# The down weights of an expert loop on ScalarE's DMA queue

## The chip, the cores and the metric

One core of a Trainium2 chip runs the whole kernel. The metric is the time of one execution on the device in microseconds. Its engines are TensorE (PE), VectorE (DVE), ScalarE (ACT), GpSimd (POOL) and SyncE (SP); each runs its own list of instructions in order, and they wait for one another through semaphores. SyncE and ScalarE put out DMAs into a hardware queue each, GpSimd into a software queue. All queues are served by the core's 16 DMA engines.

## The reference

One layer of a decoder for 1024 prompt rows and 64 sample rows, all in float32: a projection, sliding-window attention and a convolution module, an output projection, cross-attention, and then a mixture of experts in which this change lies. Of the last, what is computed is

```
t = rmsnorm(x)                               # 1088 rows of 1024
gsel = argmax(t @ w_rg + b_rg)               # one of 4 groups, 8 experts each
top_v, top_i = top_k(expert logits of that group, 2)
gate = softmax(top_v) * softmax(group logits)[gsel]
a = t @ w_gate[e]; b = t @ w_up[e]           # 1024 x 256 each
y += (silu(a) * b * gate) @ w_down[e]        # 256 x 1024
x += y
```

Each row goes through 2 of 32 experts. Gate, up and down weights of one expert are 1 MiB each.

## The kernel before

The expert loop has NB = 28 steps. Each step works on 128 gathered rows. The first 24 steps serve the 32 experts in eight groups of four: a group has three steps; in each of them 96 rows belong to an expert of the step's own, and 32 rows to the group's fourth expert. So in each of these steps two experts' weights are needed, and the loads of four experts (12 MiB) belong to three steps. The last four steps take what didn't fit, each with one expert whose number is known only at run time. Whatever is left after them runs in a dynamic loop at the end, which the change doesn't touch.

Weights lie in four slots of on-chip memory (WGU for gate and up, WD for down). `weight_plan` decides which expert goes to which slot: FREED[n] names the experts whose slots come free with step n, being one for n = 0, 1, 3, 4, 6, 7, ..., two for n = 2, 5, 8, ... up to 23, and none for 24 to 27; these are 32 in all. The first four experts are loaded ahead of the loop.

TensorE's step n (line 1209) is in this order: the gate and up product of step n+1 (L1194), two transposes of step n's activations (L1223), eight transposes of step n+2's gathered rows (L1181), the down product of step n (L1201, two halves). Ahead of a gate and up product it waits for that step's gate and up loads, ahead of a down product for the down loads, through a counting semaphore for each slot.

ScalarE's step n (line 1532) is: Silu of the gate half, after gate and up product n; the copy of the transposed activations; the copy of the first half of the down product into the output buffer YB, which there are two of. VectorE multiplies (L2088), combines rows of earlier outputs (L2098), scales the next transposed rows (L2084) and copies the second half of the down product (L2118). GpSimd gathers rows: z (L706) for the expert products and y (L715) for combining.

SyncE's queue carries all loads and stores of the loop. Its step n (line 620): when gate and up product n+1 is done, load gate and up for FREED[n+1]; when both halves of YB are ready, store the 128 rows (0.5 MiB); then load the down weights for FREED[n]:

```
                if n + 1 < NB and FREED[n + 1]:
                    sp.wait_ge(M["gu_done"], n + 2)
                    for w in FREED[n + 1]:
                        load_gate_up(sp, expert_id(w), WSLOT[w])
                store_y(n)
                for w in FREED[n]:
                    load_down(sp, expert_id(w), WSLOT[w])
```

`load_down` (L416) issues one DMA of 1 MiB, `load_gate_up` two (L411, L412). `expert_id` gives the number of an expert, a constant for the 32, and for the last four a value that is read from on-chip memory into a register of the engine.

Of the kernel before, what the change touches and what calls it, by code (L numbers as in the profile page):

```python
# [18 lines left out]
NE, FE = 32, 256  # L19
# [62 lines left out]
def rows_of(s):  # L82
    return NS if s == 0 else 128


def weight_plan():
    need = []
    for q in range(NE // 4):
        need += [("e", 4 * q + 3)] + [("e", 4 * q + r) for r in range(3)]
    need += [("o", k) for k in range(STATIC_OVER)]  # L90
    uses = {}
    for n in range(NR):
        uses[n] = [("e", 4 * (n // 3) + n % 3), ("e", 4 * (n // 3) + 3)]
    for k in range(STATIC_OVER):
        uses[NR + k] = [("o", k)]
    last = {w: n for n, ws in uses.items() for w in ws}
    slot, count, landed, freed = {}, [0] * 4, {}, {}

    def place(w, u):
        slot[w] = u  # L100
        count[u] += 1
        landed[w] = count[u]

    for u in range(4):
        place(need[u], u)
    rest = need[4:]
    for n in range(NB):
        freed[n] = []
        for w in uses[n]:
            if last[w] == n and rest:  # L110
                freed[n].append(rest[0])
                place(rest.pop(0), slot[w])
    return need, uses, slot, landed, freed, count


NEED, USES, WSLOT, LANDED, FREED, LOADS = weight_plan()


def build(nc, i, o):
# [7 lines left out]
    with ctx:  # L127
        def sb(name, cols, dt=f32, rows=128):
            return ctx.enter_context(nc.sbuf_tensor(name, [rows, cols], dt))
# [23 lines left out]
        eid_i = sb("eid_i", OVER + 1, i32)  # L153
# [133 lines left out]
        def tok_rows(t, s):  # L287

            return t[SEQ:NTOK, :] if s == 0 else t[(s - 1) * 128:s * 128, :]
# [114 lines left out]
        def expert_rows(name, e, c):  # L404

            rows = i[name][0, e] if isinstance(e, int) else i[name][0, bass.ds(e, 1)].rearrange("o a b -> (o a) b")
            return rows.rearrange("(p c) n -> p c n", c=c)

        def load_gate_up(eng, e, u):

            eng.dma_start(WGU[u][:, 0], expert_rows("w_exp_gate", e, DC)).then_inc(wgu_in[u], 16)  # L411
            eng.dma_start(WGU[u][:, 1], expert_rows("w_exp_up", e, DC)).then_inc(wgu_in[u], 16)  # L412

        def load_down(eng, e, u):

            eng.dma_start(WD[u], expert_rows("w_exp_down", e, 2)).then_inc(wdn_in[u], 16)  # L416
# [28 lines left out]
        def _(sp):  # L445
# [54 lines left out]
            for it in range(NT + 2):  # L500
                s1, s3 = it, it - 2
                if s3 >= 0:
                    sp.wait_ge(M["x1_ready"], 2 * s3 + 2)
                    k = (s3 + 2) % 4
                    sp.dma_start(tok_rows(x1_d, s3), XR[k][0:rows_of(s3), :]).then_inc(x1_out[k], 16)
                if 2 <= it + 2 < NT:
                    k = it % 4
# [49 lines left out]
            for it in range(NT + 2):  # L557
# [10 lines left out]
                if 2 <= it + 2 < NT:  # L568
                    k = (it + 2) % 4
# [30 lines left out]
            def store_y(n):  # L600
                sp.wait_ge(M["yb_readyA"], n + 1)
                sp.wait_ge(M["yb_readyD"], n + 1)
                g = min(n // PER_PASS, PASSES - 1)
                sp.dma_start(y_d[g][(n - PER_PASS * g) * 128:(n - PER_PASS * g + 1) * 128, :], YB[n % 2]).then_inc(y_out[n % 2], 16)

            over_e = {}

            def expert_id(w):

                kind, k = w  # L610
                if kind == "e":
                    return k
                if k not in over_e:
                    over_e[k] = sp.value_load(eid_i[0:1, k:k + 1], min_val=0, max_val=NE - 1)
                return over_e[k]
# [4 lines left out]
            for n in range(NB):  # L620
                if n == OVER_AT + 2:
                    sp.wait_ge(M["over_ready"], 1)
                    for s in range(5):
                        sp.dma_start(XS[s][0:rows_of(s), :], tok_rows(x2_d, s)).then_inc(M["xs_in"], 16)
                if n + 1 < NB and FREED[n + 1]:
                    sp.wait_ge(M["gu_done"], n + 2)
                    for w in FREED[n + 1]:
                        load_gate_up(sp, expert_id(w), WSLOT[w])
                store_y(n)
                for w in FREED[n]:  # L630
                    load_down(sp, expert_id(w), WSLOT[w])

            total = sp.value_load(eid_i[0:1, OVER:OVER + 1], min_val=0, max_val=OVER)
            with sp.Fori(1, OVER - STATIC_OVER + 1) as n:
                with sp.If(total > n):
                    e = sp.value_load(eid_i[0:1, bass.ds(n + (STATIC_OVER - 1), 1)], min_val=0, max_val=NE - 1)
# [643 lines left out]
        def _(act):  # L1280
# [251 lines left out]
            def expert_step(n):  # L1532
                p = n % 2
                act.wait_ge(M["gu_done"], n + 1)
                act.activation(EB[p], B[2 + p][:, 0:FE], ACT.Silu).then_inc(M["gu_exp"], 1)
                act.wait_ge(M["at_done"], n + 1)
                act.activation(AT[p], B[4 + p][:, 0:256].rearrange("p (c t) -> p c t", c=2), ACT.Copy).then_inc(M["at_ready"], 1)  # L1537

                if n >= 2:
                    act.wait_ge(y_out[p], (n // 2) * 16)  # L1540
                act.wait_ge(M["dn_done"], n * 2 + 1)
                act.activation(YB[p][:, 0:512], B[6][:, :], ACT.Copy).then_inc(M["yb_readyA"], 1)
            for n in range(NB):
                expert_step(n)
            total = act.value_load(eid_i[0:1, OVER:OVER + 1], min_val=0, max_val=OVER)
# [622 lines left out]
```

## Time and profile before

| | us |
|---|---|
| median of 3 runs | 1443.98 (1442.05 to 1446.92) |
| the profiled execution | 1444.55 |
| its span, first to last instruction | 1442.7 |
| TensorE busy in it | 1267.9 (88%) |
| VectorE busy | 769.1 (53%) |
| ScalarE busy | 308.6 (21%) |
| GpSimd busy | 123.2 (9%) |
| moved by DMA | 238.27 MB, mean 165 GB/s |

Busy time is an average over stages with different limits. The page cuts the span into 40 slices of 36 us, with a digit for the busy tenths of each; the expert loop runs from slice 29 to 39. Each view of the trace (windows, chain, timeline, one line's page) is cut out of the same execution. "idle before" names what ended the idle time; "issue" there means that nothing in the profile shows it.

### The profile page before, as it was taken

The page shows a single profiled execution, that of the slowest core. Times are in us where ns is not written, and L with a number is a line of the kernel's source. Part 1 is how long each engine was busy: PE and PEld are TensorE (multiplying, and loading weights), DVE is VectorE, ACT ScalarE, POOL GpSimd, SP SyncE. Part 2 cuts the span into 40 slices and gives each one's busy share as a digit, 9 for nine tenths or more (in the row PEclk, how much of TensorE's full clock was granted, in tenths as well). Part 3 has the DMA queues.
Part 4 walks back from the last instruction along what each step waited for, and adds up shares of the span by engine and source line. Part 5 has one row for each costly group of instructions (what it writes and reads, how often), then busy time and mean ns, then how long its engine had stood idle before and what let it go on. Part 6 is the DMA issues. An engine that isn't in the chain of part 4 may idle for free.

```text
span 1442.7 us, 17786 instructions
## 1 busy us (share of the span) xinstructions
PE 1267.9 (88%) x6455; PEld 642.7 (45%) x6455; DVE 769.1 (53%) x2207; ACT 308.6 (21%) x866; POOL 123.2 (9%) x171
## 2 busy tenths in 40 slices
PE   7988999999999767788999999997589999898980
PEld 3434545555455333443555656565333433233430
DVE  1118799999999892322444445543344234434416
ACT  1133344534453421120111111111001010110110
POOL 0000000000000001000000000000000032132105
PEclk9998899999999978898999999998599999999995
DMA  8796000300000032352005110002399999999916
GB/s 328 257 333 209 0 23 1 146 30 26 5 30 15 13 132 111 139 215 104 19 34 219 44 44 15 15 15 88 129 344 375 360 413 418 419 412 416 401 77 229
DMA packets 68320, 238.27 MB, mean 165 GB/s; under 512 B 14112, under 2 KB 28358, under 8 KB 54387
## 3 DMA queue, kind: packets, MB, share of 16 engines
q1 hardware_dynamic: 56235, 217.20, 39.2%
q0 software_dynamic: 11424, 17.85, 3.6%
q10 hardware_dynamic: 576, 2.10, 0.4%
q8 instruction: 52, 0.85, 0.2%
q14 instruction: 33, 0.27, 0.1%
HBM read 216.27 MB, written 45.77 MB: 182 GB/s over the span
## 4 chain that ended last, share of the span: by engine, by line
PE 57%; DVE 22%; DMA 7%; issue 5%; ACT 4%; SPq 4%; POOL 0%; DVEq 0%; ACTq 0%; POOLq 0%
DVE W L1645 12%; PE bank L1194 11%; PE bank L775 11%; PE bank L1147 9%; PE bank L1201 7%; DMA W<-in_w_exp_down 3%; PE bank L976 3%; SPq L496 3%; PE bank L1125 2%; PE bank L802 2%; PE bank L1085 2%; PE bank L818 2%; PE bank L1181 2%; DVE G L1589 1%; DVE W L1692 1%
## 5 line engine op out<-in xcount | busy, mean ns | idle before, releaser
L775 PE MATMUL bank<-W,G 128*128 128x512 f32 (+3 forms) x864 | 353.9, 566 | 4.3 <-DVE G L1589 3.5
L1645 DVE SCALAR_TENSOR_TENSOR W<-W,dwT 128x128 f32<-128x128 f32 (+1 forms) x1080 | 280.0, 336 | 0.0
L775 PEld LDWEIGHTS bank<-W,G 128*128 128x128 f32 (+1 forms) x864 | 158.7, 187 | 176.1 <-issue 169.8
L1194 PE MATMUL bank<-W 128*32 128x512 f32 (+1 forms) x1600 | 204.9, 612 | 16.4 <-issue 14.7
L976 PE MATMUL bank<-W 128*128 128x512 f32 (+1 forms) x288 | 129.0, 607 | 11.6 <-ACT W L1439 6.8
L1194 PEld LDWEIGHTS bank<-W 128*32 128x32 f32 (+1 forms) x1600 | 63.9, 116 | 152.9 <-issue 150.5
L1147 PE MATMUL bank<-W 128*128 128x512 f32 (+1 forms) x288 | 128.1, 598 | 0.8 <-DVE W L1913 0.6
L1201 PE MATMUL bank<-W 128*32 128x512 f32 (+1 forms) x800 | 107.4, 617 | 2.4 <-DMA W<-in_w_exp_down 1.5
L2084 DVE TENSOR_TENSOR W<-bank,cvec 128x512 f32<-128x512 f32 x56 | 36.2, 686 | 131.7 <-PE bank L1181 131.6
L976 PEld LDWEIGHTS bank<-W 128*128 128x128 f32 (+1 forms) x288 | 53.6, 189 | 80.7 <-issue 80.4
L664 POOL TENSOR_SCALAR st<-st 128x1 f32<-128x1 f32 (+3 forms) x41 | 8.1, 197 | 953.0 <-DVE st L1728 475.9
L1147 PEld LDWEIGHTS bank<-W 128*128 128x128 f32 (+1 forms) x288 | 51.9, 185 | 64.4 <-issue 64.3
L2098 DVE SCALAR_TENSOR_TENSOR G<-W,dwT,G 128x1024 f32<-128x1024 f32 (+1 forms) x54 | 69.0, 1278 | 19.1 <-issue 9.9
L2118 DVE COPY W<-bank 128x512 f32<-128x512 f32 x28 | 19.4, 691 | 99.5 <-PE bank L1201 99.5
L1537 ACT ACTIVATE W<-bank 128x256 f32<-128x256 f32 x28 | 10.8, 385 | 244.5 <-PE bank L1223 244.5
L715 POOL DMA_INDIRECT W<-y_scratch,rows_i x54 | 55.6, 1029 | 76.1 <-DMA y_scratch<-W 59.8
L1201 PEld LDWEIGHTS bank<-W 128*32 128x32 f32 (+1 forms) x800 | 29.8, 116 | 59.5 <-issue 58.0
L706 POOL DMA_INDIRECT W<-z_scratch,idx_i x28 | 28.0, 1000 | 264.4 <-PE bank L1181 244.7
L1474 ACT ACTIVATE W<-G 128x1024 f32<-128x1024 f32 (+1 forms) x9 | 9.5, 1058 | 150.9 <-DVE G L1972 150.9
L1373 ACT ACTIVATE W<-W,st 128x256 f32<-128x256 f32 (+2 forms) x68 | 32.5, 479 | 42.0 <-DVE st L1707 42.0
L1917 DVE TENSOR_REDUCE st<-bank 128x2 f32<-128x512 f32 x16 | 11.1, 692 | 53.3 <-PE bank L1085 53.3
L770 PE MATMUL bank<-cst,G 128*128 128x128 f32 (+1 forms) x160 | 23.3, 294 | 15.5 <-DVE G L1582 10.9
(294 smaller groups left out, 1383.6 us busy)
## 6 DMA issues: line engine op xcount, KB each, us to landing
W<-in_w_exp_gate SPq DMA_DIRECT2D x36, 1024.0 KB, 11.0
W<-in_w_exp_up SPq DMA_DIRECT2D x36, 1024.0 KB, 16.2
W<-in_w_exp_down SPq DMA_DIRECT2D x36, 1024.0 KB, 15.5
y_scratch<-W SPq DMA_DIRECT2D x28, 512.0 KB
y_scratch<-LG SPq DMA_DIRECT2D x1, 11264.0 KB
W<-in_cache_mem_k SPq DMA_DIRECT2D x8, 1024.0 KB, 5.5
W<-in_cache_mem_v SPq DMA_DIRECT2D x8, 1024.0 KB, 7.8
W<-in_w_in SPq DMA_DIRECT2D x4, 1792.0 KB, 24.3
```

Source lines behind the costliest of these rows:

```text
L496: sp.dma_start(o["swa_k_s"][0, :, 0:128 - DEC_T], i["cache_swa_k"][0, :, DEC_T:128]).then_inc(M["moved_out"], 16)
L715: pool.indirect_dma_start(out=CY[q % CRING][0:rows_of(s), :], out_offset=None, in_=y_d[g], in_offset=bass.IndirectOffsetOnAxis(ap=rows_i[0 ...
L775: mm = pe.matmul(bank[0:rows, at:at + hi - lo], HT[:, c, 0:rows], w[:, c, lo:hi], start=(c == 0), stop=(c == DC - 1))
L802: mm = pe.matmul(B[2 + half][:, :], HT[:, c, :], w_mk[:, c, 512 * half:512 * half + 512], start=(c == 0), stop=(c == DC - 1))
L976: mm = pe.matmul(B[half][0:n3, :], lhs, w_out[:, c, 512 * half:512 * half + 512], start=(c == 0), stop=(c == 7))
L1147: mm = pe.matmul(B[2 + half][0:n2, :], OT2[:, c, 0:n2], w_mo[:, c, 512 * half:512 * half + 512], start=(c == 0), stop=(c == DC - 1))
L1194: mm = pe.matmul(B[2 + par][lo:hi, :], HG[par][:, c, lo:hi], WGU[u][:, :, c, :], start=(c == 0), stop=(c == DC - 1), skip_group_check=True)
L1201: mm = pe.matmul(B[6 + half][lo:hi, :], AT[par][:, c, lo:hi], WD[u][:, c, 512 * half:512 * half + 512], start=(c == 0), stop=(c == 1), ski ...
L1373: act.activation(sh, sh, ACT.Exp, bias=st[:, 50 + h:51 + h], scale=SCALE, accum_out=st[:, 58 + h:59 + h]).then_inc(M["s_exp"], 2 if s2 == ...
L1645: dve.scalar_tensor_tensor(y, src, w, y, ALU.mult, ALU.add).then_inc(M["conv_tap"], 1)
L2084: dve.tensor_tensor(buf[:, 4 * half:4 * half + 4, :], B[half][:, :].rearrange("p (c t) -> p c t", c=4), gain(V_FFN + 4 * half, 4), ALU.mul ...
L2098: dve.scalar_tensor_tensor(XS[s][0:n, :], CY[q % CRING][0:n, :], gm[0:n, at:at + 1], XS[s][0:n, :], ALU.mult, ALU.add).then_inc(M["cy_used ...
```

## The change

The down loads of FREED[n] are taken out of SyncE's step and put at the end of ScalarE's step n. ScalarE first waits for the second half of down product n, the last reader of the slots. It gets an `expert_id` of its own, which waits until the numbers of the last four experts are there. The loads ahead of the loop and in the dynamic loop stay where they are.

```diff
--- before.py
+++ after.py
@@ -627,8 +627,6 @@
                     for w in FREED[n + 1]:
                         load_gate_up(sp, expert_id(w), WSLOT[w])
                 store_y(n)
-                for w in FREED[n]:
-                    load_down(sp, expert_id(w), WSLOT[w])
 
             total = sp.value_load(eid_i[0:1, OVER:OVER + 1], min_val=0, max_val=OVER)
             with sp.Fori(1, OVER - STATIC_OVER + 1) as n:
@@ -1540,6 +1538,23 @@
                     act.wait_ge(y_out[p], (n // 2) * 16)
                 act.wait_ge(M["dn_done"], n * 2 + 1)
                 act.activation(YB[p][:, 0:512], B[6][:, :], ACT.Copy).then_inc(M["yb_readyA"], 1)
+                if FREED[n]:
+                    act.wait_ge(M["dn_done"], n * 2 + 2)
+                for w in FREED[n]:
+                    load_down(act, expert_id(w), WSLOT[w])
+
+            over_e = {}
+
+            def expert_id(w):
+
+                kind, k = w
+                if kind == "e":
+                    return k
+                if k not in over_e:
+                    act.wait_ge(M["over_ready"], 1)
+                    over_e[k] = act.value_load(eid_i[0:1, k:k + 1], min_val=0, max_val=NE - 1)
+                return over_e[k]
+
             for n in range(NB):
                 expert_step(n)
             total = act.value_load(eid_i[0:1, OVER:OVER + 1], min_val=0, max_val=OVER)
```

## Rows read from the trace of the kernel before

**Rows 1.** The page, busy tenths in 40 slices of the whole span.

```profile
PE   7988999999999767788999999997589999898980
DMA  8796000300000032352005110002399999999916
```

**Rows 2.** Windows of the expert stage: length, engines' busy us, PEclk, DMA share, GB/s.

```profile
1128.00:1131.50 3.50, 3.50 (x32) 0.91 (x28) 1.58 (x7) 0.00 (x0) 0.00 (x0) 0.88 0.43 180
1140.00:1320.00 180.00, 163.88 (x1438) 57.62 (x1434) 67.14 (x81) 16.84 (x41) 43.06 (x43) 0.96 1.02 412
1360.00:1400.00 40.00, 37.69 (x118) 17.32 (x111) 7.40 (x12) 5.03 (x12) 0.17 (x1) 0.98 0.40 159
```

**Rows 3.** The chain of waits, 1180 to 1330: start us, us, what.

```profile
1189.21 25.80 DMA W<-in_w_exp_down
...
1230.58 4.83 issue
...
1273.24 19.68 DMA W<-in_w_exp_down
...
1308.49 4.99 issue
```

**Rows 4.** Timeline of TensorE: start us, us, instructions, idle before.

```profile
1152.72 7.05 PE L1194 MATMUL bank<-W 128*32 128x512 f32 x64
...
1164.39 7.05 PE L1194 MATMUL bank<-W 128*32 128x512 f32 x64
...
1192.58 9.30 PE L1194 MATMUL bank<-W 128*32 128x512 f32 x64 [4.64 <-issue]
...
1293.17 3.64 PE L1201 MATMUL bank<-W 128*32 128x512 f32 x32 [1.01 <-DMA W<-in_w_exp_down]
...
1304.85 3.64 PE L1201 MATMUL bank<-W 128*32 128x512 f32 x32
1313.48 8.60 PE L1194 MATMUL bank<-W 128*32 128x512 f32 x64 [4.99 <-issue]
```

**Rows 5.** Timeline of SyncE's issues in the last critical group.

```profile
1285.69 0.91 SPq L416 DMA_DIRECT2D W<-in_w_exp_down  x2
1290.98 0.33 SPq L411 DMA_DIRECT2D W<-in_w_exp_gate  x1
...
1298.09 0.43 SPq L416 DMA_DIRECT2D W<-in_w_exp_down  x1
...
1309.78 0.43 SPq L416 DMA_DIRECT2D W<-in_w_exp_down  x1
```

**Rows 6.** Line L416, the loads issued at 1231.85 and at 1309.78.

```profile
DMA to landing us min/median/max: 22.9/22.9/22.9
...
DMA to landing us min/median/max: 22.3/22.3/22.3
```

**Rows 7.** L447; ScalarE's L1313 issued at 43.4 and 74.0; two windows.

```profile
DMA to landing us min/median/max: 2.2/2.2/2.2
...
DMA to landing us min/median/max: 11.4/11.4/11.4
...
DMA to landing us min/median/max: 9.5/9.5/9.5
...
43.00:52.00 9.00, 7.89 (x28) 4.07 (x27) 1.89 (x3) 0.65 (x2) 0.00 (x0) 1.00 1.01 418
76.00:84.00 8.00, 7.84 (x21) 2.85 (x22) 1.03 (x3) 1.33 (x2) 0.00 (x0) 1.00 1.02 348
```

**Rows 8.** ScalarE, VectorE and TensorE beside a down product; all issues of L416.

```profile
1295.70 0.38 ACT L1535 ACTIVATE W<-bank 128x256 f32<-128x256 f32 x1
...
1297.54 0.62 DVE L2088 TENSOR_TENSOR W<-bank,W 128x256 f32<-128x256 f32 x1
...
1303.61 0.44 PE L1223 MATMUL bank<-cst,W 128*128 128x128 f32 x2
...
L416 SPq DMA_DIRECT2D W<-in_w_exp_down x33: 378/433/1107, 1012.6 to 1364.3; - x33
```

## The prediction

> **What bounds the kernel now.** I read the page first, then the expert stage (from about 1035 us on) by windows, the chain of waits, TensorE's timeline, SyncE's issues and the landings of the down loads. [rows 1] show DMA at nine tenths or more from slice 30 to 38, in which TensorE is busy too: two resources compete there. [rows 2] say which: between 1140 and 1320 us the DMA engines are 102% busy at 412 GB/s, and TensorE is busy for 163.88 of 180 us. From 1360 us on DMA is only 40% busy. The weights therefore limit a stretch that ends before 1360 us, and TensorE limits what follows.
>
> Undisturbed, one expert step is 11.67 us, from one gate and up product to the next (1152.72 to 1164.39) [rows 4]. In the chain TensorE stands idle 4.83 us at 1230.58 and 4.99 us at 1308.49 before such a product [rows 3], and 4.64 us at 1187.9 [rows 4]; "issue" is the label, but what the code waits for there is the gate and up load of an expert that is needed two steps after its slot was freed. Its place in the queue decides, so I number the gate and up products: the three stalls are before products 12, 15 and 21, that is once for most groups of four experts. The chain's two long DMA pieces, down loads of 25.80 and 19.68 us [rows 3], hide under TensorE's work but for 0.2 to 1 us each; they serve me as clock marks for the queue.
>
> **How the queue is ordered before.** All weights and stores go through SyncE's queue in the order of issue. Per group of three steps that is 12 MiB of weights and three stores of 0.5 MiB, 13.5 MiB. Marks that are one group apart: the down load issued at 1189.21 landed at 1215.01, the one of 1231.85 at 1254.75, that of 1273.24 at 1292.92, that of 1309.78 at 1332.1 [rows 3, 6]. The differences, 39.7, 38.2 and 39.2 us, divided by 13.5 MiB give 2.94, 2.83 and 2.90 us for each MiB, the gathers of GpSimd that run beside it included. I take 2.9.
>
> Now the last stall, before product 21 [rows 4, 5]. Expert 28's gate and up loads were issued at 1290.98 and had landed when the product started at 1313.48. Issued after them, so served after them, were the down load of expert 31 (1298.09) and that of expert 28 (1309.78). Product 21 needs neither: both are for down product 21, which comes after gate product 22.
>
> **The change, part by part.**
>
> (a) *Order of the weights.* In a queue of their own the down loads no longer stand behind the gate and up loads that were issued before them, and these must share the engines with them. Up to 1308.49 us the down load of expert 31 has some 10 us to be served: at half of the rate its MiB takes 2 x 2.9 = 5.8 us. It gets ahead of expert 28's pair, +2.9 us. Expert 28's down load is issued as soon as down product 19 ends (1304.85 + 3.64 = 1308.49 [rows 4]), when the pair still lacks 4.99 + 2.9 - 1.1 (part b) = 6.8 us of transfer. At equal turns 1 MiB is through in 5.8 us, before the pair: +2.9 us again. The sum is +5.8 us for the start of product 21. Bounds: none of it, if the ACT queue gets little, up to two MiB at 3.15 us (6.5 MiB passed between 1292.92 and 1313.4), 6.3 us. These +5.8 us don't add up over the groups: the engines are never idle between 1140 and 1320 [rows 2], so what counts at product 21 is how many bytes were served before it, and only these two MiB are new. The stalls before products 12 and 15 grow by the same shift, once, and the distance between them stays.
>
> How equal are the turns? The trace of before has ScalarE's queue beside a full SyncE queue twice [rows 7]. At 43.0 us it put out 1 MiB of stores, which took 0.4 + 11.4 = 11.8 us; less 2.2 us, what a small load takes to land (my deduction, from the first load of 128 KB [rows 7]), this is 109 GB/s of 418, 26%. At 73.6 us the same took 0.4 + 9.5 = 9.9 us, less 2.2 us 136 GB/s of 348, 39%; here both queues had rows of 4 KB, while in the first case those of the SyncE queue were longer. Gate, up and down loads have rows of 8 KB alike, so I take the second case or better. At 39% of 412 GB/s a MiB takes 6.5 us, and the argument above still holds (6.5 is under 6.8). The break-even is where the down loads only just keep up: 4 MiB of 13.5, 30%.
>
> The Trainium skill (DMA: Bandwidth & Descriptors, Queues, rings and completion order) says that each DMA engine takes turns between the queues for which it has work, a packet at a time. By it the down loads get half, and the sum would be the +5.8 us. The trace agrees with it only in its second case, by 39%.
>
> (b) *Earlier issue.* ScalarE issues right after the second half of the down product, SyncE after VectorE's copy (0.69 us) and the store's issue; from 1308.49 to 1309.78 this is 1.3 us, some 1.1 us earlier with the semaphore's way. It is worth something only where the engines were idle. The last such gap is 1128.0 to 1131.5 us, 43% busy [rows 2], and it ends as down loads are issued. So -1.1 us for everything after it; bounds 0 and -1.3.
>
> (c) *ScalarE.* 33 loads less the first one of the stage, so 32, move to it, with one wait for the second half of each down product. Behind the wait in its order stand Silu of the next step, then the copy of the transposed activations. Silu ran at 1295.70 [rows 8], before the down product's end (1293.17 + 3.64 = 1296.81 [rows 4]); now it follows the issue. An issue costs 0.43 us in the median and 1.11 at most [rows 8], two in each third step. So VectorE's product L2088 (1297.54 [rows 8]) starts some 0.5 us later for two loads, and its result is wanted by the transposes at 1303.61. Cover 1303.61 - 1298.16 = 5.4 us: costs nothing. What VectorE has behind it (the combining of rows, the scaling of the next step's transposed rows) slips by the same 0.5 us, for work that is due a gate product (7.05 us) later. For the last four loads the expert's number must be read too; SyncE's own gap for it was some 1.1 us, so two such loads hold ScalarE 3.1 us, under 5.4. Cost 0, but if an issue took over 2.7 us, each pair would reach the path.
>
> (d) *SyncE* loses 32 issues. It waits for TensorE or VectorE before nearly all that it issues, so 0.
>
> (e) *The waits on down loads* (0.2 to 1 us after the 25.80 and 19.68 us pieces) go. As the bytes bound the stretch, the time comes back in the next gate stall: 0.
>
> (f) *Clock.* After a stall product 12 took 9.30 us and product 21 8.60, against 7.05 [rows 4]. A stall twice as long will bring it rather to the first: +0.6 us for the last one (bounds 0 and 2.3, the whole difference again). After product 21 nothing stalls on weights in the trace of before, and 5 us more leave the remaining loads their cover, for DMA has 60% spare from 1360 us on.
>
> Sum: 5.8 - 1.1 + 0.6 = +5.3 us. The profiled execution took 1444.55 us (span 1442.7), 0.57 over the median of 1443.98. So 1449.85 for it, and 1449.3 as a median.
>
> **The rivals.**
>
> *B, the order at the gate hardly changes.* If ScalarE's queue gets about the 30% that the down loads need, they land about where they did: from -1.1 us to one MiB, +1.8, so 1443 to 1446, best value 1444.3. For it: 26% and 39% lie around 30%. Against: equal rows. The Trainium skill has a sentence near this in DMA: Bandwidth & Descriptors (Issuing engines are not separate DMA queues): starting DMAs from several engines only saves the time of issuing, as all run on the same engines. By it the change is worth (b) and (d), -1.1 us; the full engines of [rows 2] agree in that no rate can be gained.
>
> *C, faster.* If ScalarE's queue gets under 30%, its backlog grows, and the gate loads overtake it. Of the four down loads of a group one is issued before the critical pair and needed after product 21 (the second of the pair of 1285.69 [rows 5]): its 1 MiB, 2.9 us, falls from in front, with (b) 1.1 us, and the shorter stall spares some 0.5 us of clock: -4.5 us, 1439.5. From about 25% on down it would starve the down loads that are needed at once, and lose this again. For it: the 26%. Against: the window is narrow.
>
> *D, ScalarE is held up.* If an issue on ScalarE beside a deep queue takes 3.5 us rather than 0.43, a pair and Silu need, with Silu's 0.38 and the product's 0.62, some 8.2 us of a cover of 6.8 (from 1296.81 to the transposes at 1303.61): 1.4 us for each of 8 pairs, beside A's cost, 1449.3 + 11 less the half that falls into stalls: 1455. [rows 8] with 1.11 us at most speak against.
>
> **How the numbers follow.** A (two MiB get ahead) 0.55, its own range 1445 to 1453: lower end if only one gets ahead (1446.4) and the pair loses no clock, upper with 6.3 us and 2.3 us of clock (1451.5) and a new short wait. B 0.17, C 0.18, D 0.10. What counts as no change is 0.3% either way, 4.3 us, and A's +5.3 lies close to it: of A 0.39 is slower, 0.16 within. B is within. Of C 0.13 faster, 0.05 within. D slower. Together faster 0.13, same 0.38, slower 0.49. The range reaches from C's value, 1439.8, to short of D, 1454.5.
>
> **What would show it.** Right: down loads land in 5 to 9 us instead of 15 to 26; the gate and up loads' landings grow; the stalls before products 12 and 21 are some 10 us, and product 21 starts 5 us later; DMA still full from 1140 to 1320 us; from product 22 on all as before, shifted. (c) is right if the transposes L1223 never wait for L2088 after 1100 us. Wrong: gate stalls that shrink (C), down loads that still take 15 us or more (B), or pairs of issues of several us on ScalarE (D). The whole is wrong if the engines' rate changes with three queues at work, which I count on nowhere.

## The result, and the profile after

The changed kernel takes 1454.26 us (median of 13 runs, 1450.74 to 1457.87). The kernel before takes 1449.05 us (13 runs, 1442.05 to 1452.08; the three that stood ahead of the prediction are among them, and their median of 1443.98 was a low sample). The medians differ by 5.2 us. The ratio of the runs is 1.0045, with an interval of 1.003 to 1.006: 6.5 us slower, between 4 and 9. Slower was forecast, by 5.3 us. The sum is near, but two of its terms were wrong, and one wait that was put at nothing became TensorE's largest in the stage.

Windows of the changed kernel (length, busy us of the engines, PEclk, DMA share, GB/s), to be laid beside [rows 2]:

```profile
1140.00:1320.00 180.00, 162.31 (x1417) 55.34 (x1413) 64.33 (x78) 17.73 (x39) 44.07 (x43) 0.97 1.00 403
1360.00:1400.00 40.00, 39.53 (x140) 18.36 (x139) 10.06 (x14) 4.26 (x10) 1.63 (x1) 1.00 0.40 153
```

The stretch is still bound by DMA: 403 GB/s on average for 412. The one-queue kernel e2 below has 404 there, so a difference of this size comes without ScalarE's queue too.

TensorE's timeline in the changed kernel; L1192 is the gate and up product (L1194 before), L1199 the down product, L2099 VectorE's scaling of the next rows (L2084 before):

```profile
1191.33 7.08 PE L1192 MATMUL bank<-W 128*32 128x512 f32 x64 [2.01 <-DVE W L2099]
...
1219.95 7.08 PE L1192 MATMUL bank<-W 128*32 128x512 f32 x64 [3.59 <-DVE W L2099]
...
1234.12 8.77 PE L1192 MATMUL bank<-W 128*32 128x512 f32 x64 [2.29 <-DVE W L2099]
...
1261.75 8.77 PE L1192 MATMUL bank<-W 128*32 128x512 f32 x64 [2.00 <-DVE W L2099]
...
1306.73 3.64 PE L1199 MATMUL bank<-W 128*32 128x512 f32 x32
1313.11 8.77 PE L1192 MATMUL bank<-W 128*32 128x512 f32 x64 [2.74 <-issue]
...
1354.14 8.83 PE L1192 MATMUL bank<-W 128*128 128x512 f32 x16 [3.68 <-DVE W L2099]
```

These answer to [rows 4]. Products 12, 15 and 21 still start late (1191.33, 1234.12, 1313.11), but before 12 and 15 the wait isn't for weights any more. VectorE is what TensorE waits for last, and it also stops products that had no wait before: 14, 17 and 24 (1219.95, 1261.75, 1354.14). The waits of the whole stage, 1040 to 1410 us, say it in sums (who waited for whom: us in total, times, longest). First the kernel before, then the changed one:

```profile
PE bank L1194 <- issue: 14.7, 4, 5.0
...
DVE G L2098 <- DMA W<-y_scratch,rows_i: 5.0, 4, 2.4
...
PE bank L1194 <- DVE W L2084: 0.9, 1, 0.9
```

```profile
DVE G L2113 <- DMA W<-y_scratch,rows_i: 71.5, 30, 4.6
...
PE bank L1192 <- DVE W L2099: 14.9, 8, 3.7
...
PE bank L1192 <- issue: 4.7, 3, 2.7
```

VectorE's waits for gathered rows grew from 5.0 us to 71.5 us, and of that 14.9 us reached TensorE. The gates' waits for weights ("issue") did not grow, as had been forecast; they shrank from 14.7 to 4.7 us. Before product 21 both waits stand one behind the other, as the chain shows:

```profile
1311.16 0.69 DVE W L2099
1311.86 1.26 issue
```

Of the 2.74 us, TensorE waited 1.48 for VectorE's scaling and only the last 1.26 for the weights alone.

From the first gate and up product (1035.69 us before, 1033.08 after) the start of product 12 came after 156.9 us before and 158.2 after, product 21 after 277.8 and 280.0, product 24 after 314.5 and 321.1, and the end of the last down product after 368.2 and 374.8. So the loop lost 6.6 us, of which 2.2 by product 21, and 4.4 between 21 and 24, where nothing had been forecast to stall. Idle time of TensorE makes up 5.4 of them (28.2 us for 22.8), and 1.2 are slower products (busy for 346.6 us, before 345.4).

The two spans differ by 7.7 us, more than the loop. The rest lies outside it: the loop began 2.6 us earlier, and the end behind it took 42.5 us for 38.8. VectorE's line there, before and after (in its code the dynamic loop, with nothing to do in it, stands in this gap):

```profile
1414.58 15.15 DVE L2098 SCALAR_TENSOR_TENSOR G<-W,dwT,G 64x1024 f32<-64x1024 f32 x11 [9.90 <-issue]
```

```profile
1422.00 10.99 DVE L2113 SCALAR_TENSOR_TENSOR G<-W,dwT,G 64x1024 f32<-64x1024 f32 x8 [13.35 <-issue]
```

9.90 us against 13.35: in all eleven experiments below, with either queue, it is 13.3 to 13.8 us. So the profiled execution of before was 3.5 us fast at a place that the change doesn't touch. This is a good part of why it lay 4.5 us under the median of its kind, and a reason not to read 3 us out of a single pair of traces.

### The profile page after: what moved, and what is told of

Same layout as the page of the kernel before. It is cut to its first block, busy times and chain, and to the rows that moved or that the text cites. A ratio compares the mean times of both kernels' runs of the same rounds, so it can differ in the third digit from the quotient of the medians.

```text
span 1450.4 us, 17807 instructions
## 1 busy us (share of the span) xinstructions
PE 1266.7 (87%) x6455; PEld 639.2 (44%) x6455; DVE 770.6 (53%) x2207; ACT 311.0 (21%) x866; POOL 125.3 (9%) x171
## 4 chain that ended last, share of the span: by engine, by line
PE 48%; DVE 23%; DMA 13%; issue 5%; SPq 5%; ACT 4%; POOL 1%; DVEq 0%; POOLq 0%; ACTq 0%
DVE W L1660 12%; PE bank L773 10%; PE bank L1145 9%; PE bank L1192 8%; DMA W<-y_scratch,rows_i 8%; PE bank L1199 4%; PE bank L974 3%; SPq L496 3%; PE bank L1123 2%; PE bank L1083 2%; DMA y_scratch<-W 2%; PE bank L816 1%; DVE G L1604 1%; DMA W<-in_w_mv 1%; DVE W L1707 1%
## 5 line engine op out<-in xcount | busy, mean ns | idle before, releaser
L1192 PE MATMUL bank<-W 128*32 128x512 f32 (+1 forms) x1600 | 206.7, 614 | 20.3 <-DVE W L2099 15.7
L1192 PEld LDWEIGHTS bank<-W 128*32 128x32 f32 (+1 forms) x1600 | 63.3, 116 | 160.2 <-issue 136.7
L1199 PE MATMUL bank<-W 128*32 128x512 f32 (+1 forms) x800 | 105.5, 615 | 3.9 <-ACT W L1535 3.9
L2099 DVE TENSOR_TENSOR W<-bank,cvec 128x512 f32<-128x512 f32 x56 | 36.2, 685 | 88.1 <-PE bank L1179 88.0
L2133 DVE COPY W<-bank 128x512 f32<-128x512 f32 x28 | 19.3, 689 | 69.6 <-PE bank L1199 69.6
L1199 PEld LDWEIGHTS bank<-W 128*32 128x32 f32 (+1 forms) x800 | 28.7, 116 | 60.2 <-issue 55.5
L1535 ACT ACTIVATE W<-bank 128x256 f32<-128x256 f32 x28 | 10.7, 383 | 204.3 <-PE bank L1221 194.4
L1123 PE MATMUL bank<-W,G 128*128 128x128 f32 x256 | 33.1, 292 | 4.2 <-DVE W L1943 4.2
## 6 DMA issues: line engine op xcount, KB each, us to landing
W<-in_w_in SPq DMA_DIRECT2D x4, 1792.0 KB, 25.7
```

The source lines that it names most:

```text
L1123: mm = pe.matmul(B[6 + c // 4][:, (c % 4) * 128:(c % 4) * 128 + 128], MV[:, mt, c * 128:(c + 1) * 128], PT2[:, mt, c // 2, :], start=(mt = ...
L1192: mm = pe.matmul(B[2 + par][lo:hi, :], HG[par][:, c, lo:hi], WGU[u][:, :, c, :], start=(c == 0), stop=(c == DC - 1), skip_group_check=True)
L1199: mm = pe.matmul(B[6 + half][lo:hi, :], AT[par][:, c, lo:hi], WD[u][:, c, 512 * half:512 * half + 512], start=(c == 0), stop=(c == 1), ski ...
L2099: dve.tensor_tensor(buf[:, 4 * half:4 * half + 4, :], B[half][:, :].rearrange("p (c t) -> p c t", c=4), gain(V_FFN + 4 * half, 4), ALU.mul ...
```

## The experiments

The runs of one kernel scatter over some 10 us (1441.6 to 1453.7 for before), so the verdicts rest on the ratios to the kernel before with their intervals; the loop's length, from the first gate and up product to the end of the last down product, is that of one profiled execution each, and so is TensorE's idle time in it. The clock is TensorE's mean granted clock of a whole execution, as the median of the kernel's runs.

| kernel | combining | down loads | median us (runs) | ratio to before | loop us | idle us | clock |
|---|---|---|---|---|---|---|---|
| before | first | SyncE | 1448.4 to 1449.1 | 1 | 368.2 | 22.8 | 0.937 |
| after | first | ScalarE | 1454.26 (13) | 1.0045 (1.003 to 1.006) | 374.8 | 28.2 | 0.938 |
| e1 | last | ScalarE | 1451.70 (12) | 1.0029 (1.0013 to 1.0045) | 370.5 | 25.0 | 0.936 |
| e2 | last | SyncE | 1446.48 (12) | 0.9986 (0.9972 to 1.0001) | 369.9 | 23.0 | 0.938 |
| e3 | behind the loop | ScalarE | 1486.06 (4) | 1.0266 (1.0241 to 1.0292) | 353.0 | 13.9 | 0.923 |
| e5 | behind the loop | SyncE | 1480.78 (4) | 1.0219 (1.0192 to 1.0245) | 353.6 | 14.6 | 0.926 |
| e4 | first | SyncE, ahead of gate and up | 1469.36 (4) | 1.0133 (1.0104 to 1.0162) | 390.6 | 41.2 | 0.931 |
| e6 | first | SyncE, ScalarE only waits | 1447.34 (12) | 0.9994 (0.998 to 1.0008) | 367.2 | 20.8 | 0.936 |
| e7 | last | ScalarE, single ones a step later | 1447.71 (12) | 1.0000 (0.9987 to 1.0013) | 366.5 | 27.1 | 0.938 |
| e8 | last | pairs ScalarE, single ones SyncE | 1452.65 (12) | 1.0038 (1.0021 to 1.0055) | 373.0 | 29.8 | 0.935 |
| e9 | first | as e7 | 1454.10 (12) | 1.0034 (1.0012 to 1.0055) | 373.9 | 26.3 | 0.936 |
| e10 | last | SyncE, second of a pair later | 1447.24 (12) | 0.9985 (0.9969 to 1.0001) | 367.8 | 24.9 | 0.940 |
| e11 | first | SyncE, second of a pair later | 1448.49 (12) | 1.0002 (0.9987 to 1.0017) | 368.4 | 25.7 | 0.940 |

The scatter goes with the clock. Of 29 runs of before, the five with a mean clock of 0.934 or less took 1450.3 to 1453.7 us, and the five with 0.940 or more 1442.4 to 1449.9. So a few us between two kernels can be clock, and which of the two brings about the other isn't shown.

Theory Q is the prediction's: with equal turns between queues the down loads get ahead of gate and up loads that are needed sooner. Theory G came out of the trace after: a third busy queue takes turns from GpSimd's row gathers, VectorE waits for them in order, and holds back what TensorE needs.

**e1 and e2: VectorE combines last.** In both queues' versions:

```diff
                 activate(p, EB[p], AB[p]).then_inc(M["ab_ready"], 1)
-                for q in comb_at(n):
-                    ...
-                    combine(q)
                 if n + 2 < NB:
                     take_rows(None, HG[p], ...)
                 ...
                 dve.tensor_copy(YB[p][:, 512:1024], B[7][:, :])...
+                for q in comb_at(n):
+                    ...
+                    combine(q)
                 route_rest(n)
```

> The change, and VectorE combines the gathered rows of earlier outputs at the end of its step, behind the scaling of the next rows and the copy of the down product, instead of ahead of them. All bytes and all queues stay. Theory G (with three queues at work the row gathers of GpSimd come late, VectorE stands waiting for them and holds back the scaled rows that TensorE needs): the waits of the gate and up product for VectorE go, and the time is at or under the kernel before, 1443 to 1446 us where that is 1444. Theory Q (the down loads get ahead of the gate and up loads, as predicted): the gates still wait for weights, and it stays 4 to 6 us above its partner with the down loads on SyncE.

> The kernel before, with the same reordering in VectorE alone. It is the partner of e1. In the kernel before VectorE waited for gathers for 5 us in all and never held up a gate product with it, so both theories expect no change against before (within 2 us). G: e1 minus e2 is under 1.5 us. Q: e1 minus e2 is 4 to 6 us.

e2 came as both expected, or 2 us better. e1 stayed 5.2 us above it, and their intervals don't touch: so the queue costs about as much when VectorE waits for next to nothing, and G alone was wrong. Waits of e1, 1040 to 1410 us:

```profile
PE bank L1192 <- issue: 15.0, 5, 5.1
...
PE bank L1192 <- DVE W L2099: 0.9, 1, 0.9
...
DVE G L2113 <- DMA W<-y_scratch,rows_i: 0.4, 1, 0.4
```

VectorE's waits for gathers are down from 71.5 to 0.4 us, and TensorE's for VectorE from 14.9 to 0.9, but the waits for weights are back at 15.0. That VectorE's waits come through the order of its list is shown by this; that they cost the 6.5 us is not. The four kernels make a square, by their ratios. With combining first ScalarE's queue costs 6.5 us (after against before), with combining last 6.2 (e1 against e2). So VectorE's waits add 0.3 us to it, give or take some 4 (an estimate from the intervals). When they go, the waits for weights come back in their place.

Nor is it shown where e1's cost lies. TensorE waited 15.0 us for gate and up loads, and in e2 14.2 for these and 2.0 for down loads; in the loops it was idle for 25.0 and 23.0 us, and they differ by 0.6 us. Of the 3.1 us between the two profiled spans, 2.9 lie ahead of the loop.

**e3 and e5: no gathers of outputs in the loop.** comb_at(n) gives an empty list, and all 54 gathers and combinations come behind the loop.

> The change, and all gathers and combining of outputs moved behind the expert loop, so that GpSimd's queue has only the row gathers of the products beside the two others. The end grows by 36 gathers and combinations, about 50 us, and the loop loses their bytes, so up to 20 us of stalls: about 1475 us. G: equal to its partner e4 within 1.5 us. Q: 1 to 3 us above it, where gates still wait for weights.

The partner that this text calls e4 was run as e5:

> The partner of e3_late_act (whose text called it e4): down loads on SyncE as before, all gathers and combining of outputs behind the loop. Without these bytes the product gates wait less. Q (down loads get ahead of critical gate and up loads): 1 to 3 us under e3. G (slow row gathers hold VectorE): equal to e3 within 1.5 us, as there is nothing for VectorE to wait for in the loop.

The end grew more than expected (tail 93 us for 42). The difference of the medians, 5.3 us with nothing for VectorE to wait for, goes Q's way and is above its 1 to 3 us. With four runs each the intervals overlap a little, the clock differs too (0.923 and 0.926), and the two profiled loops (353.0 and 353.6 us) don't show it. So this pair doesn't decide.

**e4: gate and up loads behind the down loads, one queue.**

```diff
-                if n + 1 < NB and FREED[n + 1]:
-                    ... load_gate_up ...
                 store_y(n)
                 for w in FREED[n]:
                     load_down(sp, expert_id(w), WSLOT[w])
+                if n + 1 < NB and FREED[n + 1]:
+                    ... load_gate_up ...
```

> The kernel before, one queue, but SyncE issues the gate and up loads of a step behind the store and the down loads of the step before: the critical pair then has one MiB of down weights and half a MiB of stores more ahead of it. This measures the price that the prediction put on bytes ahead of the gate. Q: the stall before product 21 grows by 1.5 x 2.9 = 4.3 us and the time by 4 to 5 us. G makes no claim on the price, but holds that it was not paid in the changed kernel: its stalls labelled issue should stay below those seen here.

It took 20.9 us more, not 4 to 5. Windows of e4, and behind them one of before:

```profile
1040.00:1140.00 100.00, 90.10 (x784) 33.57 (x780) 37.32 (x117) 7.92 (x19) 6.94 (x7) 0.95 0.77 299
1140.00:1320.00 180.00, 157.90 (x1354) 54.71 (x1350) 59.31 (x74) 16.33 (x39) 39.46 (x40) 0.93 0.98 387
```

```profile
1040.00:1140.00 100.00, 95.65 (x826) 35.81 (x822) 38.72 (x119) 8.68 (x21) 7.93 (x8) 0.95 0.88 338
```

In the first 100 us the DMA engines are 77% busy instead of 88%, while they aren't yet saturated. At 412 GB/s the 39 GB/s less are worth 9.5 us of transfer, and the 387 GB/s behind them, for 412, another 11 (estimates from these windows and [rows 2]). Together that is the loss; that issuing later by a down product is its cause fits, but no run isolates it. So e4 doesn't measure the price of a MiB, and as a test of Q it is inconclusive.

**e6: the wait alone.**

```diff
                 act.activation(YB[p][:, 0:512], B[6][:, :], ACT.Copy).then_inc(M["yb_readyA"], 1)
+                if FREED[n]:
+                    act.wait_ge(M["dn_done"], n * 2 + 2)
```

> The kernel before with the wait of the change alone: ScalarE waits for the second half of the down product ahead of the next Silu, in the steps that free a slot; all loads stay on SyncE. Both theories: no change (within 2 us), as Silu comes some 1.1 us later under a cover of 5.4 us. If it costs 4 us or more, neither queue nor gathers matter, but ScalarE's order (theory S).

0.9994: the wait on ScalarE and the later Silu cost nothing. Theory S, that ScalarE's order is what costs, is out as far as the wait goes; the issues themselves are in e7, which is level with before.

**e7: the single down loads a step later, still on ScalarE's queue.** On e1's base; behind the YB copy of step n:

```diff
-                for w in FREED[n]:
-                    load_down(act, expert_id(w), WSLOT[w])
+                for m in ([n - 1] if n % 3 != 0 else []) + [n]:
+                    if (m % 3 == 2) == (m == n):
+                        for w in FREED[m] if m >= 0 else []:
+                            load_down(act, expert_id(w), WSLOT[w])
```

> e1 (the change, combining last), with the down loads of the steps that free one slot issued by ScalarE one step later; the pairs stay. In e1 the down loads of experts 31 and 28 were served from 1302 to 1306 and from 1312.7 us on, in part ahead of the gate and up loads for product 21. One step later the first of them starts near 1312 and no whole MiB gets ahead. Q: 3 to 5 us under e1, so equal to e2, 1446 to 1448 where before is 1448.4. If the order isn't what is left in e1, it stays at e1's 1451 to 1452.

4.0 us under e1 by the medians (the intervals meet at 1.0013), level with before and 1.2 us above e2. The same engine issues the same loads to the same queue as in e1; only the time of the 16 single ones differs. So what e1 paid hangs on when these loads are served, and not on the use of the queue. The last group in TensorE's timeline, e1's wait ahead of product 21, then e7's lines:

```profile
1314.05 9.73 PE L1192 MATMUL bank<-W 128*32 128x512 f32 x64 [5.09 <-issue]
```

```profile
1295.71 5.34 PE L1199 MATMUL bank<-W 128*32 128x512 f32 x32 [2.64 <-DMA W<-in_w_exp_down]
...
1313.94 7.07 PE L1192 MATMUL bank<-W 128*32 128x512 f32 x64 [1.21 <-issue]
...
1335.75 3.64 PE L1199 MATMUL bank<-W 128*32 128x512 f32 x32 [1.81 <-DMA W<-in_w_exp_down]
```

Ahead of the gate 5.09 us became 1.21; the later down loads take some of it (2.64 and 1.81 us). Over the whole loop they take all of it. Windows of the two loops, e1 first:

```profile
1035.13:1405.59 370.46, 345.48 (x2708) 127.92 (x2708) 134.61 (x235) 37.85 (x84) 66.11 (x62) 0.96 0.89 354
```

```profile
1036.49:1403.01 366.52, 339.41 (x2708) 131.49 (x2708) 134.44 (x235) 37.88 (x84) 65.80 (x62) 0.98 0.90 358
```

TensorE is idle for 27.1 us in e7 and for 25.0 in e1, and yet the loop is 4.0 us shorter, as TensorE is busy for 6.1 us less at a granted clock of 0.98 for 0.96. Product 21 took 9.73 us behind the wait of 5.09, and 7.07 behind that of 1.21. So the gain of this pair is clock. The medians of the clock (0.938 for 0.936) point the same way, but that the shorter waits raised it is argued, not shown.

**e8: only the pairs on ScalarE's queue.** On e1's base, with `n % 3 == 2` as the condition on ScalarE, and the rest in SyncE's step behind store_y as before.

> e1 with only the pairs of down loads (steps 2, 5, 8, ...) on ScalarE's queue, the single ones on SyncE's as before. The pairs stood ahead of the critical gate and up loads in one queue already, and the single ones stay behind them. Q: 3 to 5 us under e1, equal to e2 (1446 to 1448). If the cost comes with any use of ScalarE's queue beside the gathers, half of e1's distance to e2 stays, 1449 to 1450.

1.0038, 1 us above e1: neither expectation. I had looked only at the gate. TensorE's down products in e8:

```profile
1176.53 5.58 PE L1202 MATMUL bank<-W 128*32 128x512 f32 x32 [5.48 <-DMA W<-in_w_exp_down]
...
1258.93 5.34 PE L1202 MATMUL bank<-W 128*32 128x512 f32 x32 [6.40 <-DMA W<-in_w_exp_down]
...
1338.22 4.95 PE L1202 MATMUL bank<-W 128*32 128x512 f32 x32 [6.83 <-DMA W<-in_w_exp_down]
```

They wait 5.48, 6.40 and 6.83 us, for single down loads that stand in SyncE's queue behind a pair of gate and up loads. Beside it, ScalarE's queue serves a pair of down loads that isn't needed before these (its packets run from 1165.5 to 1176.2, 1248.0 to 1259.6 and 1326.9 to 1336.9 us). Here Q's mechanism is seen as waits, with another victim: a load that is needed next and isn't in the queue that gets ahead.

**e9: e7's order with combining first.** The edit of e7 on the changed kernel itself.

> The change as it is (combining ahead, as before) with ScalarE's single down loads issued one step later, as in e7. The order theory Q is then served as in e7, and only theory G is left: VectorE waits for row gathers and holds the scaled rows. G: 2 to 4 us above e7, so 1450 to 1452 where before is 1448.5, with TensorE waiting for VectorE ahead of gate products in the trace. If G costs nothing once the order is right, 1447 to 1448.5.

1454.1 us, 1.0034 against e7's 1.0000 (the intervals meet in their last 0.01%), so combining first costs about 5 us when the single loads are late, where with SyncE's queue alone (before against e2) it costs 2. Waits of e9:

```profile
DVE G L2115 <- DMA W<-y_scratch,rows_i: 43.5, 21, 3.9
...
PE bank L1199 <- DMA W<-in_w_exp_down: 13.7, 6, 3.5
...
PE bank L1192 <- DVE W L2101: 6.1, 5, 2.5
```

43.5 us of VectorE waiting for gathers; TensorE's own waits for VectorE are 6.1 us, and 13.7 are for down loads that now come late. In all TensorE is idle no longer than in e7 (26.3 and 27.1 us). The 7.4 us between the two profiled loops are busy time (347.6 and 339.4), so here too the pair shows the cost as clock.

**e10 and e11: the second down load of each pair behind the critical gate and up loads, one queue.** On e2's base and on before:

```diff
                     for w in FREED[n + 1]:
                         load_gate_up(sp, expert_id(w), WSLOT[w])
+                if n and FREED[n - 1][1:]:
+                    w = FREED[n - 1][1]
+                    load_down(sp, expert_id(w), WSLOT[w])
                 store_y(n)
-                for w in FREED[n]:
+                for w in FREED[n][:1]:
                     load_down(sp, expert_id(w), WSLOT[w])
```

> All on SyncE's queue, combining last (e2), and of each pair of down loads the second is issued behind the gate and up loads of the next step: it is needed only after the gate product that stalls. Q with its price of 2.9 us for each MiB ahead of the gate: the stall before product 21 shrinks by 2.9 us, the time is 2 to 4 us under e2, 1443 to 1445 where before is 1448.5. If the order of a single queue isn't what sets the stalls, equal to e2.

> The kernel before with the same later issue of the second load of each pair, combining ahead as before. Q: 2 to 4 us under before. Together with e10 it says whether the order of VectorE's combining adds anything with one queue for the weights (e2 against before gave 0.9986, 0.9972 to 1.0001).

The 2 to 4 us of theory Q did not come. e10 is level with e2, as its second expectation had it, and e11 is level with before. TensorE's timeline in e11 (L1197 gate and up, L1204 down):

```profile
1218.98 5.33 PE L1204 MATMUL bank<-W 128*32 128x512 f32 x32 [3.54 <-DMA W<-in_w_exp_down]
...
1296.24 3.64 PE L1204 MATMUL bank<-W 128*32 128x512 f32 x32 [2.83 <-DMA W<-in_w_exp_down]
...
1312.97 7.07 PE L1197 MATMUL bank<-W 128*32 128x512 f32 x64 [1.41 <-issue]
...
1326.42 7.07 PE L1197 MATMUL bank<-W 128*32 128x512 f32 x64 [1.56 <-issue]
...
1335.86 3.64 PE L1204 MATMUL bank<-W 128*32 128x512 f32 x32 [1.12 <-DMA W<-in_w_exp_down]
```

The stall ahead of product 21 did shrink, from 4.99 to 1.41 us, but product 22 now waits 1.56 and down products 3.54, 2.83 and 1.12. From 1040 to 1410 us all waits for weights together are 18.9 us, where before has 16.2. Taking a MiB from in front of one deadline only brings the next one up, since the bytes of the whole stretch stay. No kernel of the series beats before clearly: e2 and e10 are at 0.9986 and 0.9985, with intervals that just reach 1.

## Why the prediction was right or wrong

**What bounds the stage** held: the engines are full from 1140 to 1320 us in both traces, and TensorE sets the end.

**Step (a), equal turns.** Held, by packets, and the counts show it. DMA queues of the changed kernel (packets, MB, share of 16 engines' time), first for 1201 to 1205 us with two queues at work, then 1194 to 1196 with three:

```profile
q1 hardware_dynamic: 222, 1.35, 81.0%
q0 software_dynamic: 214, 0.30, 20.2%
```

```profile
q10 hardware_dynamic: 56, 0.46, 55.1%
q1 hardware_dynamic: 54, 0.37, 44.4%
q0 software_dynamic: 53, 0.04, 6.3%
```

In those 2 us the queues got 56, 54 and 53 packets, and the down loads 55% of the engines' time. The prediction took 39% or more from [rows 7], and 26% for its other case, by dividing bytes by the time from issue to landing. Counted by packets the trace of before has equal turns already: 160 and 160 for SyncE's and ScalarE's queue from 48 to 52 us, 217 and 215 from 78 to 82. Service began late, as the next step says, and the first case had longer packets on SyncE's queue. The rule of the Trainium skill (DMA: Bandwidth & Descriptors, Queues, rings and completion order), a packet in turn from each queue, is borne out by these counts. A single down load in the full stretch took 5.3 to 6.6 us from its first packet to its last, for 5.8 by the prediction.

**Step (a), the second MiB** failed. I counted the down load of expert 28 as served from the moment of its issue. ScalarE's issues in the changed kernel:

```profile
1189.60 0.33 ACTq L416 DMA_DIRECT2D W<-in_w_exp_down  x1
...
1298.76 0.34 ACTq L416 DMA_DIRECT2D W<-in_w_exp_down  x1
...
1311.09 0.33 ACTq L416 DMA_DIRECT2D W<-in_w_exp_down  x1
```

Two stretches of its queue: 1189.6 to 1193 us, right behind the first of these issues, then 1307 to 1313.1, which ends where product 21 begins:

```profile
q1 hardware_dynamic: 191, 1.20, 84.4%
q0 software_dynamic: 193, 0.23, 18.7%
```

```profile
q1 hardware_dynamic: 316, 1.81, 71.2%
q0 software_dynamic: 316, 0.70, 29.4%
q10 hardware_dynamic: 19, 0.04, 1.7%
```

Of the load issued at 1189.60 nothing is served in the next 3.4 us, and that of expert 28, issued at 1311.09, came too late for product 21 at 1313.11 (the 0.04 MB are the end of the load of 1298.76). It is so throughout: of 16 down loads that ScalarE issued from 1150 to 1352 us (of a pair the first), each had its first packet 3.1 to 3.6 us behind the issue. One MiB got ahead, not two: the term is 2.9 us, not 5.8, and with the 1.1 of (b) 1.8 us, where 2.2 was measured at product 21. That is one execution against one, and the scatter is as large. That the choice of the queue and the time of the single loads cost something is shown by e1 against e2 and e7 (5.2 and 4.0 us by the medians); where in the loop it falls isn't, nor how much of it is clock.

The sign of landings in 5 to 9 us was half met: a single down load's last packet came some 9 to 10 us behind the issue, that of the second of a pair 13 to 15, the late start included.

**Step (a), the growing stalls** failed. The stalls before 12 and 21 of some 10 us were not seen (2.01 and 2.74), and VectorE's waits stand in their place. In e1, without these, the waits for weights are 15.0 us, where e2 has 16.2 with the down loads' and before as well. So no trace shows the forecast growth.

**Step (b), 1.1 us gained**: not told apart from chance. The DMA share of 1040 to 1140 us rose from 0.88 to 0.91, but with SyncE's queue alone e6 and e2 have 0.90 and 0.92.

**Step (c), ScalarE**: right as far as ScalarE's issues go (e6; an issue took 0.34 us in the median, most pairs 0.8 to 0.9, the longest 1.4), and the transposes waited for VectorE's product as long as before (4.8 us). One wait stands beside it: TensorE waited 2.95 us for ScalarE's copy at 1185.67, while VectorE and SyncE went on late at the same moment; in e1 and e7 it is 1.5, in before 0.5 at most, and its cause is open.

**Step (c), VectorE**: here is the wait that was put at nothing. The step says that what VectorE has behind its product slips by 0.5 us only. Nothing in the sum priced what a third queue takes from GpSimd's gathers, although I noted that "the gathers of GpSimd that run beside it included" in the price of a MiB. In the counts above the gathers got 53 packets per us beside one queue and 26 beside two. They moved 0.30 MB in 4 us, then 0.04 MB in 2 us (0.04 to 0.07 MB in other such stretches). A turn brings them little: of the 5447 packets of their queue from 1140 to 1320 us, 3394 carry 4 bytes and the others 4 KB. Counted out in order, the 30 gathers of outputs issued in that stretch had their last packet 12.8 us behind the issue in before and 19.3 in the changed kernel (medians); with combining last it is 10.7 in e2 and 17.8 in e1. So the third queue slows them, whatever VectorE does. VectorE combines in the order of its list, ahead of the rows for the next product. This is how it comes to the largest single wait, ahead of product 24 in the changed kernel:

```profile
1343.24 1.28 DVE L2113 SCALAR_TENSOR_TENSOR G<-W,dwT,G 128x1024 f32<-128x1024 f32 x1 [1.81 <-DMA W<-y_scratch,rows_i]
1348.13 1.28 DVE L2113 SCALAR_TENSOR_TENSOR G<-W,dwT,G 128x1024 f32<-128x1024 f32 x1 [3.60 <-DMA W<-y_scratch,rows_i]
1351.60 1.29 DVE L2113 SCALAR_TENSOR_TENSOR G<-W,dwT,G 128x1024 f32<-128x1024 f32 x1 [2.19 <-DMA W<-y_scratch,rows_i]
1352.80 1.28 DVE L2099 TENSOR_TENSOR W<-bank,cvec 128x512 f32<-128x512 f32 x2
```

Three combinations, each at the end of a wait for a gather (1.81, 3.60, 2.19 us), then the scaling at 1352.80, and product 24 at 1354.14 after 3.68 us. That one wait is most of the 4.4 us lost between products 21 and 24. What the term is worth isn't settled. By the ratios combining first costs 2.3 us beside the change (after against e1, with intervals that overlap) and 4.9 beside e7's order (e9), but 2.0 of either is there without ScalarE's queue (before against e2). What is left, 0.3 and 2.9 us, isn't clear of nothing. The queue costs 6.5 us with VectorE's waits and 6.2 without, so it looks as if one kind of wait covers the other.

**Steps (d) and (e)** held in that SyncE's shorter list and the vanished down waits gave nothing back.

**Step (f), 0.6 us of clock** failed with its cause: product 21 took 8.77 us after a wait of 2.74, about as before (8.60). The clock fell elsewhere: product 12 took 7.08 us instead of 9.30, but 17 took 8.77 and 24 took 8.83, each behind a wait for VectorE and each some 7.1 before.

**The rivals.** B and C rested on ScalarE's queue getting under a third of the turns; the counts exclude it. (C's value is 1439.5 where it is worked out and 1439.8 in the range.) D's pairs of long issues did not occur. None of them named a loss through the engine that consumes the gathers. That the total came out near, +5.3 for +6.5, is luck as far as the traces go: a second MiB that wasn't paid stands against a wait that wasn't foreseen. What the queue costs without that wait, 6.2 us, is also near the forecast, but no trace shows it as the stalls that the forecast was made of.

## What to carry to other kernels

Moving loads to another queue of the same engines brought no bandwidth here (403 GB/s for 412); it changed who is served first, to equal turns for each packet. So list every user of the engines, the gathers with small packets too, and ask of each who waits for it in order, and behind which instruction. In this stretch, bound by bytes, mending one deadline brought up the next. Fewer bytes did give time back in the loop (353 us for 368 in e3 and e5, without the gathers of outputs); an earlier start wasn't tried. And before a wait in a trace is called the price of a change, take the wait away and see what the change costs then: here 6.2 us of 6.5.

## What was not expected of the hardware

How strictly the turns are by packet: each of three busy queues got nearly the same number (56, 54, 53 in 2 us), whatever their size, so a queue of 8 KB rows got 0.46 MB and the gathers 0.04 MB. A down load issued by ScalarE into full engines was not served for 3.1 to 3.6 us; the one issued at 1368.36 us, where the engines were 40% busy, for 1.0. The gap at VectorE's dynamic loop, idle in the record, took 9.90 us in one profiled execution and 13.3 to 13.8 us in the twelve others.
